# Low parts of weight slabs four to six, moved from GpSimd to VectorE inside three norms

## The chip, the cores and the metric

The kernel runs on one core of a Trainium2 chip. The metric is the device time of one execution in microseconds; three executions of the kernel before took 3517.63, 3519.49 and 3524.07 us, with a median of 3519.49 us. A profile is taken from one further execution.

## The reference, cut to what matters

Two transformer-like blocks run over 512 tokens of width 1024, in float32. The first has differential attention, a gated recurrence and a product-key expert layer. The second has four mixers: pooling, convolution, latent attention, pooling. Each mixer starts with a norm whose result meets a wide projection:

```
def rms_norm(x, g):
    y = xf * lax.rsqrt(jnp.mean(xf * xf, axis=-1, keepdims=True) + NORM_EPS)
    return (y * g.astype(jnp.float32)).astype(x.dtype)

def pool_mixer(xn, w_in, w_grp, scale, w_out):
    u, z = jnp.split(xn @ w_in, 2, axis=-1)      # w_in: 1024 x 4096
    ...
def conv_mixer(xn, w_in, conv_w, w_out):
    b, c, h, z = jnp.split(xn @ w_in, 4, axis=-1)  # w_in: 1024 x 8192
    ...
```

The change touches only how the first weights of `w_in` are prepared while the norm ahead of them runs, in the two pooling mixers and the convolution mixer.

## The kernel before, in words

Activations lie transposed: 128 channels on the partitions, 512 tokens along the free dimension, eight such pieces k = 0 to 7 for the width of 1024. Every float32 product is made of three matmuls in a reduced float32 format. A number is split into a high part (a rounded copy) and a low part (the number less its high part), and `product` (L264 to L269) sums low weight by high activation (L267), high weight by low activation (L268) and high by high (L269).

Weights come in slabs of 128 x 1024 numbers, 512 KB each. A slab feeds one output tile of `w_in`: eight products k = 0 to 7, so 24 matmuls of 512 columns. Four slab places are used in a ring (`RING = 4`), and four PSUM banks (`ring_banks`) take the output tiles in turn. For each slab SyncE issues the load once the slab four before it is used up; ScalarE writes the high part (`slab_high`, L1533); then GpSimd (`split_slab`, L826) or VectorE (`slab_low`, L2002) writes the low part over the loaded numbers. Which of the two makes a slab's low part is fixed in advance (`_low_counts`, L100), and TensorE waits on the counter of that engine (`slab_in`, L674). Before the change GpSimd makes the low parts of slabs 0 to 6 of `pin0`, `cin` and `pin1`, the input projections of the first pooling, the convolution and the last pooling mixer. VectorE makes those from slab 7 on.

While a norm runs, TensorE is kept busy with tiles 0 to 3 (`first_tiles`, L926). They use the activations before the norm's factor of each token is applied ("raw" parts); VectorE multiplies the factor into these results later (`scale_first`, L2061). Tile 4 is the first that takes the normed activations, from the tile `xx`. In its loop TensorE waits, for each k, until the low part of normed piece k is there (the semaphore `xnr`, L993).

On VectorE the order of the norm is written out by hand (`norm`, L2092 to L2105). For k = 0 to 7 it multiplies piece k by the gain and the token factor into one of three PSUM banks (L2099, the "normed piece k"), and then makes the low part of piece k-1 (`lo(k - 1)`, L2090), for which ScalarE has meanwhile made the high part (L1581). `scale_first` comes ahead of k = 0 (tiles 0 and 1), k = 3 (tile 2) and k = 6 (tile 3), and each waits for its tile to be done. `lo(7)` comes last. ScalarE's order in the same stretch is: result 0, high part of slab 4, result 1, high of pieces 0 to 2, high of slab 5, result 2, high of pieces 3 to 5, high of slab 6, result 3, high of pieces 6 and 7, high of slab 7. After the norm VectorE goes on with the mixer's own work, and makes the low parts of slabs 7, 8 and so on within it.

The latent attention's norm and the norm of the expert layer run through the same function, with their slabs split by GpSimd; they are not touched.

Of the kernel before, what the change touches and what calls it, by code (L numbers as in the profile page):

```python
# [74 lines left out]
def _starts(parts, at):  # L75
    out = {}
    for name, n in parts:
        out[name] = at
        at += n
    return out, at  # L80


SLAB_AT, N_FIRST = _starts(_FIRST, 0)
# [8 lines left out]
def _low_counts():  # L92

    n, counts, vector = [0, 0], {}, set()
    for name, start, size in [(x, SLAB_AT[x], k) for x, k in _FIRST] + [("u", U_AT, KEYS)] + [(x, SLAB_AT[x], k) for x, k in _SECOND]:
        if name == "sk":
            continue
        who = name in BY_VECTOR
        for slab in range(start, start + size):
            by_vector = (who and not (name in ("pin0", "cin", "pin1") and slab < start + 7) or  # L100
                         name == "u" and slab >= U_AT + AHEAD * TT)
            n[by_vector] += 1
            counts[slab] = n[by_vector]
            if by_vector:
                vector.add(slab)
    return counts, vector


LOW_N, VECTOR_SLABS = _low_counts()


# [135 lines left out]
FIRST_OF = dict(mix="ak", ffn="wq", pool0="pin0", conv="cin", mla="mlat", pool1="pin1")  # L247
# [12 lines left out]
def at(base, i, step):  # L260

    return base if i is None else i * step + base
# [35 lines left out]
def build(nc, a):  # L298

    with ExitStack() as ctx:  # L300
# [206 lines left out]
        def raw_parts(name, *columns):  # L507

            parts = [nc.alloc_sbuf_tensor_at(f"raw_{name}{i}", [P, n, T], F32R, offset=base + 4 * column)[:]
                     for i, (column, n) in enumerate(columns)]  # L510

            def raw(k):
                out = []
                for half in range(2):
                    x, n = half * KD + k, 0
                    for part, (_, size) in zip(parts, columns):
                        if n <= x < n + size:
                            out.append(part[:, x - n, :])
                        n += size
                return out  # L520
            return raw
# [5 lines left out]
            pool0=raw_parts("pool0", (place["vhi0"], KD), (place["gbuf"], 4), (place["ge"], 4)),  # L527
            conv=raw_parts("conv", (place["y_lo"], KD), (place["y_hi"], KD)),
            mla=raw_parts("mla", (place["cbuf"], 2 * KD)),
            pool1=raw_parts("pool1", (place["pooled_hi"] + 2 * T, KD), (place["zb"] + 2 * T, KD)))  # L530
# [121 lines left out]
        def slab(s):  # L652

            return whi[s % RING], wlo[s % RING]

        def normed(name, k):

            if name in STREAMED and name != "fin2":
                return psB[:, (0, 1)[k % 2] if name == "mla" else (0, 1, 3)[k % 3], :]
            return xn[:, k, 0:T]  # L660
# [8 lines left out]
        def slab_n(s):  # L669
            return s + 1 - 2 * (s > SLAB_AT["sk"])  # L670
# [146 lines left out]
        @block.gpsimd  # L817
        def _(pool):
            pool.memset(ones, 1.0).then_inc(s_ones, 1)
            pool.wait_ge(s_ones, 1)  # L820

            def split_slab(s, i=None):

                pool.wait_ge(whr, at(slab_n(s), i, RING))
                w_hi, w_lo = slab(s)
                pool.tensor_tensor(w_lo, slot[s % RING], w_hi.bitcast(F32), ALU.subtract).then_inc(split, 1)  # L826

            def split_slabs(s0, n):
                with pool.Fori(0, n // RING) as i:
                    for r in range(RING):  # L830
                        split_slab(s0 + r, i)
                for s in range(s0 + n // RING * RING, s0 + n):
                    split_slab(s)

            def split_v(b, gi):

                for r in range(4):
                    pool.wait_ge(p_vh, at(4 * b + r + 1, gi, 8))
                    pool.tensor_tensor(vlo[b][:, r, :], vbuf[b][:, r, :], vhi[b][:, r, :].bitcast(F32),  # L839
                                       ALU.subtract).then_inc(p_vs, 1)  # L840

            split_slabs(0, SLAB_AT["ri"])

            pool.wait_ge(s_rope, 2 * HEADS)
            pool.memset(pairT, 0.0).then_inc(g_z, 1)
            split_slabs(SLAB_AT["ri"], 4)
            pool.wait_ge(g_x, 1)
            pool.tensor_tensor(kd, kd, kk, ALU.mult).then_inc(g_q, 1)
            pool.wait_ge(g_x, 3)
            pool.tensor_tensor(qd, qd, q_rec, ALU.mult).then_inc(g_q, 1)  # L850
            split_slabs(SLAB_AT["wo"], SLAB_AT["sk"] - SLAB_AT["wo"])

            split_slabs(U_AT, AHEAD * TT)
            with pool.Fori(0, 16) as i:
                for b in range(2):
                    split_v(b, i)
            for name in ("pin0", "cin"):
                for x in range(7):
                    split_slab(SLAB_AT[name] + x)
            split_slabs(SLAB_AT["mlat"], SLAB_AT["pin1"] - SLAB_AT["mlat"])  # L860
            for x in range(7):
                split_slab(SLAB_AT["pin1"] + x)


# [1130 lines left out]
        def _(dve):  # L1995
            step = Steps(dve, own)

            def slab_low(s, i=None, per=RING):

                dve.wait_ge(whr, at(slab_n(s), i, per))  # L2000
                w_hi, w_lo = slab(s)
                dve.tensor_tensor(w_lo, slot[s % RING], w_hi.bitcast(F32), ALU.subtract).then_inc(split_v_, 1)  # L2002
# [60 lines left out]
            def norm(name, src, dst, g, meta=False, width=D):  # L2063

                k0, kn = NORM_AT[name], NORM_K[name]
                if name in STREAMED:
                    token_factors(name)
                    factor = psB[:, 2, :]
                else:
                    dve.wait_ge(squ, k0 + kn)  # L2070
                    w = T
                    if meta:
                        w = TM
                        dve.tensor_scalar(ms[:, T:TM], psB[:, 2, 0:M], 1.0 / width, EPS, ALU.mult, ALU.add)
                    dve.tensor_scalar(ms[:, 0:T], psB[:, 3, :], 1.0 / width, EPS, ALU.mult, ALU.add).then_inc(msr, 1)
                    newton(name, rstd[:, 0:w], w)
                    factor = rstd[:, 0:T]
                if NORM_I[name]:
                    dve.wait_ge(xnr, k0)
                wide = name in SPLIT_AT  # L2080

                def lo(k):

                    dve.wait_ge(xhi, SPLIT_AT[name] + k + 1)
                    if name.endswith("lat"):
                        x = k + QL * (name == "kvlat")
                        full, low, high = latn[:, x, :], lat_lo[:, x, :], lat_hi[:, x, :]
                    else:
                        full, low, high = normed(name, k), xlo[:, k, :], xh[:, k, :]
                    dve.tensor_tensor(low, full, high.bitcast(F32), ALU.subtract).then_inc(xnr, 1)  # L2090

                for k in range(kn):  # L2092
                    if name in FIRST_OF and k in (0, 3, 6):
                        for r in {0: (0, 1), 3: (2,), 6: (3,)}[k]:
                            scale_first(name, r)
                    banks = 2 if name == "mla" else 3
                    if name in STREAMED and wide and k >= banks:
                        dve.wait_ge(xnr, k0 + k - banks + 1)
                    dve.scalar_tensor_tensor(dst(k), src(k), g(k), factor, ALU.mult, ALU.mult).then_inc(xsc if wide else xnr, 1)  # L2099
                    if wide and k:  # L2100
                        lo(k - 1)
                if wide:
                    lo(kn - 1)
                for x in range(4, RAW_TILES.get(name, 0)):
                    scale_first(name, x)  # L2105
                if meta:
                    for k in range(kn):
                        ins = dve.scalar_tensor_tensor(xm[:, k, :], hM[:, k, :], g(k), rstd[:, T:TM], ALU.mult, ALU.mult)
                    ins.then_inc(xm_s, 1)
                    dve.wait_ge(xm_h, 1)  # L2110
                    dve.wait_ge(xm_s, 1)
                    dve.tensor_tensor(xmlo, xm[:, 0:KD, :], xmh.bitcast(F32), ALU.subtract).then_inc(xm_l, 1)
# [484 lines left out]
            cin = SLAB_AT["cin"]  # L2597
# [247 lines left out]
```

## Time and profile before

| | before |
|---|---|
| median of three runs | 3519.49 us |
| profiled execution | 3520.89 us |
| its span, first to last instruction | 3519.0 us |
| TensorE matmul busy | 3463.0 us, 98% of the span |
| TensorE weight load busy | 2835.1 us, 81% |
| VectorE busy | 2067.2 us, 59% |
| ScalarE busy | 1150.9 us, 33% |
| GpSimd busy | 755.2 us, 21% |
| mean granted TensorE clock | 0.992 of full speed |

The span counts from the first to the last instruction on the core; 1.89 us of the profiled execution's time lie around it. PE is TensorE's matmuls, PEld its weight loads, DVE is VectorE, ACT ScalarE, POOL GpSimd and SP SyncE. An engine's row in a timeline gives the idle time just before an instruction in brackets, with the instruction that ended it.

### The profile page before, as it was taken

What the parts mean: (1) busy time and instruction counts of PE and PEld (TensorE: products, weight loads), DVE (VectorE), ACT (ScalarE), POOL (GpSimd) and SP (SyncE); (2) the same over time, 40 slices, a digit from 0 to 9 for tenths busy, and PEclk for the clock granted to TensorE, in tenths of its full rate; (3) what the DMA queues carried; (4) which work ended last, traced back from release to release, by engine and by line L of the source; (5) the groups of instructions that cost most, each with busy time, mean ns of one, the idle gap of its engine ahead of it and who ended that gap; (6) DMA issues with size and microseconds to landing.
All of it is one profiled execution on the core that took longest, in us unless ns stands there. A gap on an engine that the chain in (4) does not pass through costs nothing.

```text
span 3519.0 us, 45525 instructions
## 1 busy us (share of the span) xinstructions
PE 3463.0 (98%) x17068; PEld 2835.1 (81%) x17068; DVE 2067.2 (59%) x3163; ACT 1150.9 (33%) x1558; POOL 755.2 (21%) x304
## 2 busy tenths in 40 slices
PE   8989999999999999999999999999999999999998
PEld 7767888888888888888888888888888777778887
DVE  3464639998888855555555576554444444445573
ACT  3244333344444432111111232233332434433322
POOL 3202335410000014444444300010000342132000
PEclk9999999999999999999999999999999999999999
DMA  3201234445555575444444322222232221122322
GB/s 121 66 13 49 83 100 144 144 130 193 177 183 188 174 239 198 191 191 191 191 191 191 126 96 96 91 100 96 97 99 95 92 91 49 37 66 93 99 89 91
DMA packets 143843, 435.30 MB, mean 124 GB/s; under 512 B 12000, under 2 KB 45024, under 8 KB 135392
## 3 DMA queue, kind: packets, MB, share of 16 engines
q1 hardware_dynamic: 143712, 433.47, 35.7%
q8 instruction: 92, 1.51, 0.2%
q14 instruction: 39, 0.32, 0.0%
HBM read 364.22 MB, written 69.21 MB: 123 GB/s over the span
## 4 chain that ended last, share of the span: by engine, by line
PE 48%; issue 38%; POOL 10%; DVE 2%; ACT 1%; DMA 0%; POOLq 0%; SPq 0%; DVEq 0%; ACTq 0%
PE ring_banks L267 14%; PE ring_banks L269 14%; PE ring_banks L268 14%; POOL vlo L839 6%; POOL wlo L826 4%; PE ring_banks L1474 1%; PE work_banks L1443 1%; PE work_banks L1446 1%; PE work_banks L1461 0%; PE work_banks L268 0%; PE work_banks L269 0%; PE work_banks L267 0%; PE ring_banks L1159 0%; ACT probs L1664 0%; PE work_banks L972 0%
## 5 line engine op out<-in xcount | busy, mean ns | idle before, releaser
L267 PE MATMUL ring_banks<-xx,wlo 128*128 128x512 f32 x2736 | 1077.2, 394 | 3.8 <-DVE wlo L2002 2.4
L269 PE MATMUL ring_banks<-xx,whi 128*128 128x512 f32 x2736 | 1067.6, 390 | 0.0
L268 PE MATMUL ring_banks<-xx,whi 128*128 128x512 f32 x2288 | 892.2, 390 | 0.1
L1533 ACT ACTIVATE whi<-slot 128x1024 fp32r<-128x1024 f32 x427 | 451.7, 1060 | 1015.7 <-DMA slot<-w 589.1
L826 POOL TENSOR_TENSOR wlo<-slot,whi 128x1024 fp32r<-128x1024 f32 x168 | 420.7, 2510 | 1425.1 <-ACT whi L1533 1425.0
L269 PEld LDWEIGHTS ring_banks<-xx,whi 128*128 128x128 f32 x2736 | 514.7, 188 | 109.1 <-issue 0.3
L267 PEld LDWEIGHTS ring_banks<-xx,wlo 128*128 128x128 f32 x2736 | 515.0, 188 | 108.5 <-issue 2.5
L839 POOL TENSOR_TENSOR vlo<-v,vhi 128x1024 fp32r<-128x1024 f32 x128 | 323.1, 2554 | 924.0 <-ACT vhi L1836 924.0
L268 PEld LDWEIGHTS ring_banks<-xx,whi 128*128 128x128 f32 x2288 | 430.7, 188 | 87.5 <-issue 0.2
L2002 DVE TENSOR_TENSOR wlo<-slot,whi 128x1024 fp32r<-128x1024 f32 x259 | 315.3, 1222 | 144.7 <-ACT whi L1533 134.6
L1836 ACT ACTIVATE vhi<-v 128x1024 fp32r<-128x1024 f32 x128 | 125.0, 1048 | 551.2 <-DMA v<-v 551.2
L2500 DVE TENSOR_TENSOR ge<-ge,gbuf 128x512 f32<-128x512 f32 x128 | 89.0, 695 | 328.2 <-DMA ge<-early 328.2
L267 PE MATMUL ring_banks<-ghi,vlo 128*128 128x512 f32 x512 | 199.5, 390 | 3.1 <-POOL vlo L839 2.3
L268 PE MATMUL ring_banks<-glo,vhi 128*128 128x512 f32 x512 | 199.2, 389 | 0.0
L269 PE MATMUL ring_banks<-ghi,vhi 128*128 128x512 f32 x512 | 199.2, 389 | 0.0
L267 PE MATMUL work_banks<-ghi,vlo 128*128 128x512 f32 x512 | 199.2, 389 | 0.0
L268 PE MATMUL work_banks<-glo,vhi 128*128 128x512 f32 x512 | 199.2, 389 | 0.0
L269 PE MATMUL work_banks<-ghi,vhi 128*128 128x512 f32 x512 | 199.2, 389 | 0.0
L2504 DVE TENSOR_TENSOR glo<-ge,ghi 128x512 fp32r<-128x512 f32 x128 | 153.0, 1195 | 4.4
L2476 DVE TENSOR_TENSOR oneI<-hits,gate 128x1024 bf16<-128x1024 bf16 x128 | 151.1, 1222 | 6.5
L2151 DVE TENSOR_TENSOR hT<-hT,ring_banks 128x512 f32<-128x512 f32 x40 | 27.4, 686 | 180.2 <-PE ring_banks L269 180.2
L1822 ACT ACTIVATE stage<-work_banks 128x512 f32<-128x512 f32 x128 | 130.2, 1096 | 0.0
(443 smaller groups left out, 4850.9 us busy)
## 6 DMA issues: line engine op xcount, KB each, us to landing
slot<-w SPq DMA_DIRECT2D x301, 512.0 KB, 3.5
slot<-u SPq DMA_DIRECT2D x128, 512.0 KB, 4.0
v<-v SPq DMA_DIRECT2D x32, 2048.0 KB, 11.6
early<-early SPq DMA_DIRECT2D x128, 256.0 KB, 4.0
gates<-stage SPq DMA_DIRECT2D x64, 512.0 KB, 5.2
gbuf<-gates SPq DMA_DIRECT2D x32, 1024.0 KB, 4.8
ge<-early SPq DMA_DIRECT2D x32, 1024.0 KB, 7.3
hT<-xT SPq DMA_DIRECT2D x8, 256.0 KB, 6.4
```

What stands on the lines that cost most here:

```text
L267: pe.matmul(out, w[1], x[0], start=start, stop=False)
L268: pe.matmul(out, w[0], x[1], start=False, stop=False)
L269: return pe.matmul(out, w[0], x[0], start=False, stop=stop)
L826: pool.tensor_tensor(w_lo, slot[s % RING], w_hi.bitcast(F32), ALU.subtract).then_inc(split, 1)
L839: pool.tensor_tensor(vlo[b][:, r, :], vbuf[b][:, r, :], vhi[b][:, r, :].bitcast(F32), ALU.subtract).then_inc(p_vs, 1)
L1533: act.activation(whi[s % RING], slot[s % RING], ACT.Copy).then_inc(whr, 1)
L1822: act.activation(stage[t % 2].rearrange("p g r t -> p (g r) t")[:, :, 4 * c:4 * c + 4] .rearrange("p j t -> p t j"), psB[:, q, :].rearrang ...
L1836: act.activation(vhi[b][:, r, :], vbuf[b][:, r, :], ACT.Copy).then_inc(p_vh, 1)
L2002: dve.tensor_tensor(w_lo, slot[s % RING], w_hi.bitcast(F32), ALU.subtract).then_inc(split_v_, 1)
L2476: ins = dve.tensor_tensor(oneI[:, part, b:b + BATCH, :], hits, row(gate_part), ALU.mult)
L2500: step(dve.tensor_tensor(weight, weight, gbuf[:, b, :, r, :], ALU.mult))
L2504: dve.tensor_tensor(glo[:, b, r, :].rearrange("p (t n) -> p t n", n=STAGE), weight, ghi[:, b, :, r, :].bitcast(F32), ALU.subtract).then_in ...
```

## The change

VectorE makes the low parts of slabs 4, 5 and 6 of `pin0`, `cin` and `pin1` in the norm itself: after pieces k = 2, 5 and 7 and the low part of the piece before. GpSimd makes those of slabs 0 to 3 only. The counts on which TensorE waits follow.

```diff
@@ _low_counts
-            by_vector = (who and not (name in ("pin0", "cin", "pin1") and slab < start + 7) or
+            by_vector = (who and not (name in ("pin0", "cin", "pin1") and slab < start + 4) or
@@ GpSimd
             for name in ("pin0", "cin"):
-                for x in range(7):
+                for x in range(4):
                     split_slab(SLAB_AT[name] + x)
             split_slabs(SLAB_AT["mlat"], SLAB_AT["pin1"] - SLAB_AT["mlat"])
-            for x in range(7):
+            for x in range(4):
                 split_slab(SLAB_AT["pin1"] + x)
@@ VectorE, norm, in the loop over k
                     if wide and k:
                         lo(k - 1)
+                    if name in ("pool0", "conv", "pool1") and k in (2, 5, 7):
+                        slab_low(SLAB_AT[FIRST_OF[name]] + 4 + k // 3)
                 if wide:
                     lo(kn - 1)
```

## Rows read from the trace of the kernel before

**Rows 1.** The page: the span, and TensorE's share.
```profile
span 3519.0 us, 45525 instructions
PE 3463.0 (98%) x17068; PEld 2835.1 (81%) x17068; DVE 2067.2 (59%) x3163; ACT 1150.9 (33%) x1558; POOL 755.2 (21%) x304
```

**Rows 2.** Busy time in three windows: length, PE, PEld, DVE, ACT, POOL, clock, DMA.
```profile
2024.00:2045.00 21.00, 21.00 (x95) 17.38 (x94) 18.42 (x33) 13.23 (x20) 7.24 (x3) 1.00 0.31 101
2330.00:2350.00 20.00, 20.00 (x90) 16.57 (x89) 15.97 (x26) 12.28 (x17) 7.23 (x3) 1.00 0.29 93
3208.00:3228.00 20.00, 20.00 (x89) 16.53 (x89) 15.94 (x28) 12.76 (x18) 7.22 (x3) 1.00 0.29 91
```

**Rows 3.** The page's groups: low parts of slabs on GpSimd and on VectorE.
```profile
L826 POOL TENSOR_TENSOR wlo<-slot,whi 128x1024 fp32r<-128x1024 f32 x168 | 420.7, 2510 | 1425.1 <-ACT whi L1533 1425.0
L2002 DVE TENSOR_TENSOR wlo<-slot,whi 128x1024 fp32r<-128x1024 f32 x259 | 315.3, 1222 | 144.7 <-ACT whi L1533 134.6
```

**Rows 4.** VectorE's timeline, first pooling norm and after: start, duration, instruction.
```profile
2028.22 0.75 DVE L2099 SCALAR_TENSOR_TENSOR work_banks<-hT,wfg,work_banks 128x512 f32<-128x512 f32 x1
...
2035.10 0.68 DVE L2090 TENSOR_TENSOR xx<-work_banks,xx 128x512 fp32r<-128x512 f32 x1
...
2036.35 1.45 DVE L2090 TENSOR_TENSOR xx<-work_banks,xx 128x512 fp32r<-128x512 f32 x2
...
2043.58 1.23 DVE L2002 TENSOR_TENSOR wlo<-slot,whi 128x1024 fp32r<-128x1024 f32 x1
2044.72 0.69 DVE L2538 TENSOR_TENSOR window<-upad 128x512 f32<-128x512 f32 x1
```

**Rows 5.** TensorE's timeline, tile 4 of the first pooling projection.
```profile
2037.00 0.39 PE L267 MATMUL ring_banks<-xx,wlo 128*128 128x512 f32 x1
...
2038.36 0.39 PE L267 MATMUL ring_banks<-xx,wlo 128*128 128x512 f32 x1
```

**Rows 6.** ScalarE's timeline, first pooling norm: the high part of slab 6.
```profile
2033.86 1.05 ACT L1533 ACTIVATE whi<-slot 128x1024 fp32r<-128x1024 f32 x1
```

**Rows 7.** VectorE's timeline, convolution norm.
```profile
2336.94 0.70 DVE L2061 TENSOR_TENSOR ring_banks<-ring_banks,rstd 128x512 f32<-128x512 f32 x1 [1.47 <-PE ring_banks L269]
...
2342.38 0.70 DVE L2061 TENSOR_TENSOR ring_banks<-ring_banks,rstd 128x512 f32<-128x512 f32 x1 [0.98 <-PE ring_banks L269]
...
2344.90 1.45 DVE L2090 TENSOR_TENSOR xx<-work_banks,xx 128x512 fp32r<-128x512 f32 x2
```

**Rows 8.** TensorE's timeline, tile 4 of the convolution projection, k = 7.
```profile
2346.94 0.39 PE L267 MATMUL ring_banks<-xx,wlo 128*128 128x512 f32 x1
```

**Rows 9.** VectorE's timeline, last pooling norm.
```profile
3214.83 0.70 DVE L2061 TENSOR_TENSOR ring_banks<-ring_banks,rstd 128x512 f32<-128x512 f32 x1 [0.74 <-PE ring_banks L269]
...
3220.27 0.70 DVE L2061 TENSOR_TENSOR ring_banks<-ring_banks,rstd 128x512 f32<-128x512 f32 x1 [0.98 <-PE ring_banks L269]
...
3222.79 1.45 DVE L2090 TENSOR_TENSOR xx<-work_banks,xx 128x512 fp32r<-128x512 f32 x2
```

**Rows 10.** TensorE's timeline, tile 4 of the last pooling projection, k = 7.
```profile
3224.83 0.39 PE L267 MATMUL ring_banks<-xx,wlo 128*128 128x512 f32 x1
```

**Rows 11.** VectorE, then TensorE: a restart after a wait, in latent attention.
```profile
3126.21 1.23 DVE L2707 TENSOR_TENSOR mz<-ring_banks,mz 128x1024 f32<-128x1024 f32 x1 [4.36 <-PE ring_banks L1474]
...
3127.49 0.50 PE L267 MATMUL ring_banks<-xx,wlo 128*128 128x512 f32 x1 [1.32 <-DVE mz L2707]
3127.83 0.40 PE L268 MATMUL ring_banks<-mz_lo,whi 128*128 128x512 f32 x1
```

**Rows 12.** VectorE beside GpSimd: one instruction, then one line, min/median/max ns.
```profile
2324.99 2.32 DVE L2019 TENSOR_TENSOR token_factor<-token_factor,token_mean 128x4 f32<-128x4 f32 x1
...
L2090 DVE TENSOR_TENSOR xx<-work_banks,xx x40: 681/684/692, 417.4 to 3223.5; 128x512 fp32r<-128x512 f32 x40
```

**Rows 13.** Busy time and granted clock in two broken stretches, columns as in rows 2.
```profile
150.00:160.00 10.00, 7.85 (x37) 5.24 (x36) 3.98 (x8) 5.67 (x11) 3.97 (x3) 1.00 0.32 105
230.00:240.00 10.00, 6.81 (x29) 5.24 (x29) 8.21 (x14) 3.87 (x8) 0.00 (x0) 0.64 0.00 0
```

## The prediction

> **What bounds the kernel now.** The page comes first: TensorE's matmuls fill 98% of a span of 3519.0 us [rows 1], so time can only be won or lost where TensorE waits, or is made to wait. The second view is the busy time by window, for the three norms that are edited. TensorE is busy all of 21.00, 20.00 and 20.00 us in them, though three GpSimd slab splits run in each (POOL 7.24, 7.23 and 7.22 us) [rows 2]. So GpSimd's low parts are early enough, and nothing that the change takes away is on the path. The third view is the two timelines laid side by side, VectorE's low parts of the normed pieces against TensorE's use of them: they show how much room is left. It is little. The last low part, of piece 7, ends at 2036.35 + 1.45 = 2037.80 in the first pooling norm, and TensorE starts on k = 7 at 2038.36 [rows 4, 5]: 0.56 us. In the convolution norm it is 2346.35 against 2346.94, 0.59 us [rows 7, 8], and in the last pooling norm 3224.24 against 3224.83, 0.59 us [rows 9, 10].
>
> **The change part by part.**
>
> *Removed.* Nine GpSimd subtractions, of 7.24 / 3 = 2.41 us each here (2.51 on average in the kernel [rows 3]). Nobody waits for them, so the credit is nothing. GpSimd's next slabs come a whole mixer later. Could GpSimd have held VectorE up, so that its absence shortens the norm? One row shows such a thing: a VectorE instruction on 128 x 4 numbers took 2.32 us beside GpSimd's splits of slabs 2 and 3 [rows 12], which stay where they are. The low parts of pieces never show it: 681 to 692 ns over 40 of them, with a GpSimd split beside some [rows 12]. I take nothing. The Trainium skill, page "SBUF — State Buffer", section "SBUF: two separate sides", says the same in rule form: the two engines share a port pair as an exclusive lock, and VectorE needs it when it has two SBUF inputs. The norm's instructions read one operand from PSUM, so by that rule too the relief is nothing, where a lock on each would have been worth microseconds; the trace agrees.
>
> *Added.* Nine VectorE subtractions of 128 x 1024. One lasts 1.22 us [rows 3], and the instruction behind it starts 2044.72 - 2043.58 = 1.14 us after it [rows 4], since the ends overlap. I charge 1.14; the ends are 1.14 and 1.28 (the duration plus some 0.06 us if the next one cannot overlap). What is queued behind: the remaining pieces, their low parts, `scale_first` of tiles 2 and 3, and the mixer's work. TensorE waits for the low parts, k by k.
>
> *First pooling norm.* From the third piece (2028.22) to the last low part VectorE has no idle gap: the 12 timeline rows between this one and the last two low parts carry no bracket [rows 4]. So the splits at k = 2 and k = 5 move everything behind by 2 x 1.14 = 2.28 us. The one at k = 7 costs less. The last two low parts take 1.45 us where the second would start 0.60 us after the first and end 0.68 later, 1.28 in all: `lo(7)` waits 0.17 us for ScalarE's high part, and the split fills that. So 1.14 - 0.17 = 0.97, and the last low part ends at 2037.80 + 2.28 + 0.97 = 2041.05. A restart after a wait: the release at 3126.21 + 1.23 = 3127.44, the matmul at 3127.49, the next 0.34 later instead of the usual 0.23 [rows 11] (six matmuls in 2038.36 - 2037.00 = 1.36 us [rows 5]); 0.05 + 0.11 = 0.16 us. TensorE is late by 2041.05 + 0.16 - 2038.36 = 2.85 us. It comes in steps: k = 5, due at 2037.00, has its low part at 2035.10 + 0.68 + 2.28 = 2038.06, so 1.22 us of the 2.85 are there first [rows 4, 5].
>
> *Convolution norm.* Here VectorE waits for tile 2 (1.47 us) and tile 3 (0.98 us) ahead of `scale_first` [rows 7]. The split at k = 2 stands just ahead of the first wait and the one at k = 5 just ahead of the second. With 0.08 us of overlap each, the first fits (1.14 below 1.55), and the second sticks out by 1.14 - 1.06 = 0.08. With 0.97 for k = 7 the last low part ends at 2346.35 + 0.08 + 0.97 = 2347.40, and TensorE is late by 2347.40 + 0.16 - 2346.94 = 0.62 us.
>
> *Last pooling norm.* The waits are 0.74 and 0.98 us [rows 9]. The first split sticks out by 1.14 - 0.82 = 0.32; the second adds 0.08, 0.40 in all. The last low part ends at 3224.24 + 0.40 + 0.97 = 3225.61, and TensorE is late by 3225.61 + 0.16 - 3224.83 = 0.94 us [rows 9, 10].
>
> *Covers.* The high parts that the splits need are ready: slab 6's in the first norm at 2033.86 + 1.05 = 2034.91 [rows 6], or some 1.2 us later once pushed by the split at k = 2, against a split at 2036.35 + 0.60 + 2.28 = 2039.2. Slab 4 is used from 2038.36 - 7 x 0.68 = 2033.6 and now ready at about 2028.22 + 1.26 + 1.23 = 2030.7; slabs 5 and 6 are used 5.4 us apart behind it, and their splits end some 3 and 4 us ahead. Slab 7's low part, at 2043.58 + 1.23 before [rows 4], comes 3.25 us later, 2048.1; tile 7 starts three tiles of 5.44 us behind tile 4, at 2049.9 plus the 2.85 us of stall. So no slab is late. If that cover went, each microsecond would be one of TensorE's. SyncE issues its loads when TensorE has freed a slab, hence later by the stall itself, and nothing new waits for them.
>
> *The sum.* 2.85 + 0.62 + 0.94 = 4.41 us, all on the path, since TensorE has nothing else to do in its order and no later wait of it is released by something that runs free of it. With 1.28 in place of 1.14 it is at most 9 x 0.14 = 1.3 more, 5.7. On the profiled execution's own time: 3520.89 + 4.41 = 3525.30 us (span 3523.4). The median of the runs shown is 1.40 us below that execution, so 3519.49 + 4.41 = 3523.9 us, 0.13% above before.
>
> **The rivals.**
>
> *The stall also lowers TensorE's clock (slower by over 0.2%).* The place is tile 4 of the first pooling projection, where the stall is longest. For it: in a stretch with 6.81 of 10 us busy the granted clock was 0.64, so some of it at the lower level of 1.2 GHz [rows 13]. Against it: a stretch with 7.85 of 10 us busy kept 1.00 [rows 13], and 2.85 us in 10 leave 7.15, between the two. The price of one such stretch is 10 x (1 - 0.64) = 3.6 us: 4.4 + 3.6 = 8.0, so 3527.5 us. It decides from 7.0 us (0.2%) on, thus with a single such drop.
>
> *The stalls are covered (no change).* If the low parts were not what TensorE waits for, or if VectorE's new work ran in gaps that the brackets hide, only 0 to 1 us would remain: 3519.5 to 3520.5. For it: in the convolution norm two of three splits do fall into gaps. Against: the first pooling norm has no gap, and L993 makes the wait plain.
>
> *GpSimd's split was on the path (faster).* Moving to the engine that takes 1.22 instead of 2.41 us would give up to 9 x 1.19 = 10.7 us back: 3508.8. Against it stand three windows without a single idle moment of TensorE [rows 2]. The Trainium skill, "GPSIMD Engine Reference", section "Engine selection", puts elementwise work on a tile on VectorE, GpSimd being about twice as slow with two inputs; the trace agrees on the ratio, but not that it matters here.
>
> **How the numbers follow.** Forecast 73%, clock 11%, covered 12%, faster 4%. About 0.2%, 7.0 us, is what a measurement of this kernel can tell from no change (the three runs span 6.4 us). The forecast's 4.4 to 5.7 us lie inside; I give 6 of its 73 to ending above 7.0, from an error in the overlaps or between medians. Slower: 11 + 6 = 17%. Faster: 3 of the 4%. Within: 80%. The range starts below the covered case, with the scatter of medians, at 3518.0, and ends above the clock case at 3529.0.
>
> **What would show it.** TensorE should show new waits for L2090 at L267: in steps of 1.2 to 2.9 us in all in the first pooling norm, about 0.6 in the convolution norm and 0.9 in the last. VectorE's L2002 should have 268 instructions, L826 159. The last low parts should end 3.25, 1.05 and 1.37 us later. Wrong would be: no wait of TensorE in these windows, a wait for `wlo`, a clock below 1.00 behind a stall, or L2090 rows much shorter than 684 ns.

## The result, and the profile after

The changed kernel takes 3527.07 us at the median of 20 runs (3523.54 to 3532.13), the kernel before 3522.48 us over its own 20 (3517.63 to 3527.11). The ratio of after to before is 1.0014, with a 95% interval of 1.0007 to 1.0020: 0.14% slower, some 4.6 to 4.9 us, below the 0.2% that was set as the bound. The forecast was 4.4 us slower, 0.13%. As a time the forecast was 3523.9 us, since it started from the median of three runs (3519.49); the median over 20 runs of the kernel before is 3.0 us higher, and with it the forecast would read 3526.9.

The page of the changed kernel: the span, the share of the engines, and the two groups that exchange nine instructions. Columns as in [rows 1, 3].

```profile
span 3526.8 us, 45525 instructions
PE 3470.1 (98%) x17068; PEld 2838.8 (80%) x17068; DVE 2075.9 (59%) x3172; ACT 1151.2 (33%) x1558; POOL 734.1 (21%) x295
L826 POOL TENSOR_TENSOR wlo<-slot,whi 128x1024 fp32r<-128x1024 f32 x159 | 399.8, 2520 | 1434.4 <-ACT whi L1533 1434.1
L2002 DVE TENSOR_TENSOR wlo<-slot,whi 128x1024 fp32r<-128x1024 f32 x268 | 326.1, 1222 | 142.8 <-ACT whi L1533 132.9
```

GpSimd loses 21 us of work, VectorE takes on 8.7 us, and the kernel gets slower. The waits of TensorE over the whole execution (in total, times, longest) have one wait that was not there before; the other entries agree within 0.2 us, but for one (7.2 for 9.3 us at `wT`, in the first block's attention, which the change doesn't touch):

```profile
PE ring_banks L267 <- DVE xx L2090: 3.0, 5, 0.9
```

Five waits for the low parts of normed pieces: three in the first pooling norm, one in each of the others. TensorE's timeline has them:

```profile
2040.76 0.50 PE L267 MATMUL ring_banks<-xx,wlo 128*128 128x512 f32 x1 [0.95 <-DVE xx L2090]
...
2042.02 0.50 PE L267 MATMUL ring_banks<-xx,wlo 128*128 128x512 f32 x1 [0.29 <-DVE xx L2090]
...
2043.75 0.50 PE L267 MATMUL ring_banks<-xx,wlo 128*128 128x512 f32 x1 [0.77 <-DVE xx L2090]
2044.08 0.40 PE L268 MATMUL ring_banks<-xx,whi 128*128 128x512 f32 x1
...
2352.94 0.50 PE L267 MATMUL ring_banks<-xx,wlo 128*128 128x512 f32 x1 [0.33 <-DVE xx L2090]
...
3231.74 0.50 PE L267 MATMUL ring_banks<-xx,wlo 128*128 128x512 f32 x1 [0.63 <-DVE xx L2090]
```

They stand at k = 5, 6 and 7 in the first norm and at k = 7 in the two others. The brackets sum to 3.0 us and understate the loss, in two ways. Each counts from the modelled end of the matmul before, which is 0.39 us long while one starts every 0.23 us: 0.16 us more for each wait. And the matmul behind a waiting one starts 0.33 us after it (2044.08 - 2043.75) and not 0.23, as in [rows 11]: 0.10 to 0.11 us more. 3.0 + 5 x 0.27 = 4.35 us.

VectorE's timeline in the first pooling norm, with the three new splits and the low parts of the last two pieces ([rows 4] before):

```profile
2032.14 1.21 DVE L2002 TENSOR_TENSOR wlo<-slot,whi 128x1024 fp32r<-128x1024 f32 x1
2033.27 0.69 DVE L2061 TENSOR_TENSOR ring_banks<-ring_banks,rstd 128x512 f32<-128x512 f32 x1
...
2037.64 1.21 DVE L2002 TENSOR_TENSOR wlo<-slot,whi 128x1024 fp32r<-128x1024 f32 x1
...
2041.28 0.68 DVE L2090 TENSOR_TENSOR xx<-work_banks,xx 128x512 fp32r<-128x512 f32 x1
2041.88 1.21 DVE L2002 TENSOR_TENSOR wlo<-slot,whi 128x1024 fp32r<-128x1024 f32 x1
2043.02 0.68 DVE L2090 TENSOR_TENSOR xx<-work_banks,xx 128x512 fp32r<-128x512 f32 x1
```

The next instruction starts 1.13 to 1.14 us behind a split. The last low part ends at 2043.70 and TensorE starts at 2043.75.

The profiled executions differ by 7.8 us in span, more than 4.4. To see what belongs to the change, cut each trace at an instruction that all kernels have: the first one of the token factor in each norm (L2032; its line moves by a few in the others), and the last addition of a tile to `hT`. Before:

```profile
2015.49 0.16 DVE L2032 TENSOR_SCALAR token_mean<-work_banks 128x4 f32<-128x4 f32 x1 [10.48 <-PE work_banks L922]
...
2324.17 0.16 DVE L2032 TENSOR_SCALAR token_mean<-work_banks 128x4 f32<-128x4 f32 x1 [2.82 <-PE work_banks L875]
...
2762.12 0.16 DVE L2032 TENSOR_SCALAR token_mean<-work_banks 128x4 f32<-128x4 f32 x1 [2.90 <-PE work_banks L875]
...
3202.05 0.16 DVE L2032 TENSOR_SCALAR token_mean<-work_banks 128x4 f32<-128x4 f32 x1 [2.74 <-PE work_banks L875]
...
3504.41 0.69 DVE L2151 TENSOR_TENSOR hT<-hT,ring_banks 128x512 f32<-128x512 f32 x1 [8.45 <-PE ring_banks L269]
```

And after:

```profile
2018.14 0.16 DVE L2032 TENSOR_SCALAR token_mean<-work_banks 128x4 f32<-128x4 f32 x1 [10.46 <-PE work_banks L922]
...
2329.70 0.16 DVE L2032 TENSOR_SCALAR token_mean<-work_banks 128x4 f32<-128x4 f32 x1 [2.82 <-PE work_banks L875]
...
2768.25 0.16 DVE L2032 TENSOR_SCALAR token_mean<-work_banks 128x4 f32<-128x4 f32 x1 [2.90 <-PE work_banks L875]
...
3208.16 0.16 DVE L2032 TENSOR_SCALAR token_mean<-work_banks 128x4 f32<-128x4 f32 x1 [2.74 <-PE work_banks L875]
...
3511.47 0.69 DVE L2153 TENSOR_TENSOR hT<-hT,ring_banks 128x512 f32<-128x512 f32 x1 [8.45 <-PE ring_banks L269]
```

The differences of neighbouring rows are the lengths of four stages. All traces of this study, as the difference to before in us (the length itself for before):

| kernel | start to first cut | A: first pooling | B: convolution | C: latent attention | D: last pooling | A to D |
|---|---|---|---|---|---|---|
| before | 2015.49 | 308.68 | 437.95 | 439.93 | 302.36 | 1488.92 |
| after | +2.65 | +2.88 | +0.60 | -0.02 | +0.95 | +4.41 |
| first norm alone | +3.10 | +2.86 | -0.01 | +0.11 | +0.10 | +3.06 |
| splits left out | -3.80 | -0.02 | +0.18 | +0.39 | +0.19 | +0.74 |
| splits behind the norm | +1.70 | +0.09 | +0.26 | 0.00 | +0.19 | +0.54 |
| one more subtraction | +4.22 | +4.37 | +1.45 | +0.28 | +2.20 | +8.30 |
| three more, first norm | +1.76 | +6.88 | +0.66 | +0.09 | +1.00 | +8.63 |
| slab 3 on VectorE | -0.78 | -0.05 | -0.85 | -0.79 | -0.84 | -2.53 |

The first column holds unchanged code and scatters over 8 us (2011.69 to 2019.71); so does what lies behind the last cut, over 1.4 us. That is where the rest of the 7.8 us is: 2.65 + 4.41 + 0.74. The stages behind the first cut repeat to about 0.4 us (column C in the kernels that leave it alone: -0.02 to +0.39). Nearly all of this scatter is one wait: at the head of B, C and D TensorE waits for the norm's token factor. In C, before and in the kernel of experiment 2:

```profile
2765.42 1.16 PE L891 MATMUL work_banks<-const,token_factor 128*128 128x128 f32 x8 [0.58 <-DVE token_factor L2021]
...
2762.15 1.16 PE L897 MATMUL work_banks<-const,token_factor 128*128 128x128 f32 x8 [0.94 <-DVE token_factor L2027]
```

The wait is 0.60, 0.58 and 0.60 us long in B, C and D before, and 0.78, 0.94 and 0.80 in experiment 2, whose stages are longer by 0.18, 0.39 and 0.19. Over B to D it is 0.74 us longer there, 0.39 in experiment 3, 0.25 in experiment 1, 0.43 in experiment 4, 0.16 in experiment 5 and 0.08 shorter in the changed kernel. With it taken off, the sum A to D is 0.00 for "splits left out", 0.15 for "splits behind the norm" and 4.49 for the change. What makes this wait longer in one trace than in another is not shown. So one trace tells a difference in a stage that 20 runs of the whole kernel tell only just.

### The profile page after: what moved, and what is told of

Same layout as the page of the kernel before. It is cut to its first block, busy times and chain, and to the rows that moved or that the text cites. A ratio compares the mean times of both kernels' runs of the same rounds, so it can differ in the third digit from the quotient of the medians.

```text
span 3526.8 us, 45525 instructions
## 1 busy us (share of the span) xinstructions
PE 3470.1 (98%) x17068; PEld 2838.8 (80%) x17068; DVE 2075.9 (59%) x3172; ACT 1151.2 (33%) x1558; POOL 734.1 (21%) x295
## 4 chain that ended last, share of the span: by engine, by line
PE 47%; issue 38%; POOL 10%; DVE 3%; ACT 1%; DMA 0%; POOLq 0%; SPq 0%; DVEq 0%; ACTq 0%
PE ring_banks L267 14%; PE ring_banks L269 13%; PE ring_banks L268 13%; POOL vlo L839 6%; POOL wlo L826 4%; PE ring_banks L1474 1%; PE work_banks L1443 1%; PE work_banks L1446 1%; PE work_banks L1461 0%; DVE xx L2090 0%; PE work_banks L268 0%; PE work_banks L269 0%; PE work_banks L267 0%; DVE work_banks L2099 0%; PE ring_banks L1159 0%
## 5 line engine op out<-in xcount | busy, mean ns | idle before, releaser
L826 POOL TENSOR_TENSOR wlo<-slot,whi 128x1024 fp32r<-128x1024 f32 x159 | 399.8, 2520 | 1434.4 <-ACT whi L1533 1434.1
L2002 DVE TENSOR_TENSOR wlo<-slot,whi 128x1024 fp32r<-128x1024 f32 x268 | 326.1, 1222 | 142.8 <-ACT whi L1533 132.9
```

## The experiments

**1. The first pooling norm alone.** Only `pin0` gets the changed split; the convolution and the last pooling norm stay as before.

```diff
-            by_vector = (who and not (name in ("pin0", "cin", "pin1") and slab < start + 7) or
+            by_vector = (who and not (name in ("pin0", "cin", "pin1") and slab < start + (4 if name == "pin0" else 7)) or
...
-                for x in range(7):
+                for x in range(4 if name == "pin0" else 7):
                     split_slab(SLAB_AT[name] + x)
...
+                    if name == "pool0" and k in (2, 5, 7):
+                        slab_low(SLAB_AT[FIRST_OF[name]] + 4 + k // 3)
```

> Only the first pooling norm is changed; convolution and last pooling norms are as before. Theory (VectorE's chain is what TensorE's tile 4 waits for, and each norm has its own price): TensorE waits in tile 4 of the first pooling projection, 2.85 us in all, and nowhere else anew; time 2.85 us (0.08%) above before. Rival (the loss is spread evenly, or comes from something outside the norms): about a third of the change's 4.6 us, 1.5 us, or no new wait in the trace.

Measured: 3526.22 us against 3522.67, a ratio of 1.0007 (0.9998 to 1.0015), an interval that holds both 1 and the 2.85 us expected; the stages decide. The trace has stage A 2.86 us longer, B, C and D within 0.11 us, and this one new wait for another engine in TensorE's list:

```profile
PE ring_banks L267 <- DVE xx L2090: 2.0, 3, 1.0
```

The norms add up independently: 2.86 here, and the change has 0.60 and 0.95 more in B and D. An even spread is out.

**2. The removal without the addition.** Nobody makes the low parts of slabs 4 to 6; TensorE waits for the high part and takes it in place of the low, so these tiles lack the product of low weight and high activation, with as many matmuls as before.

```diff
+            if s in LEFT_OUT:
+                eng.wait_ge(whr, slab_n(s))
+                return
...
-            return whi[s % RING], wlo[s % RING]
+            return whi[s % RING], whi[s % RING] if s in LEFT_OUT else wlo[s % RING]
...
-                for x in range(7):
+                for x in range(4):
                     split_slab(SLAB_AT[name] + x)
```

> Nobody makes the low parts of slabs 4, 5 and 6 of the three projections; TensorE waits for their high parts and uses the high part twice, so these tiles lack their low-weight product. This is the change's removal without its addition. Theory (GpSimd's splits were hidden): 0 us against before, within 0.5 us in the trace's stages. Rival (GpSimd's splits were on the path or held VectorE up): faster than before, by up to 10.7 us if all of them were on it, and shorter norm instructions.

Measured: 3522.99 us against 3522.67, a ratio of 1.0003 (0.9994 to 1.0012). Stage A is 308.66 us against 308.68. Three windows over the norms, columns as in [rows 2]:

```profile
2020.00:2042.00 22.00, 22.00 (x98) 18.23 (x98) 19.39 (x34) 13.81 (x20) 0.00 (x0) 1.00 0.31 97
2326.00:2348.00 22.00, 22.00 (x99) 18.21 (x98) 17.90 (x28) 12.26 (x17) 0.00 (x0) 1.00 0.31 96
3204.00:3226.00 22.00, 22.00 (x99) 18.20 (x98) 17.84 (x32) 12.75 (x18) 0.00 (x0) 1.00 0.29 95
```

GpSimd does nothing there, TensorE is as full as before. Taking the splits from GpSimd gives 0.02 us in A and nothing in B and D, where the factor's wait accounts for the 0.18 and 0.19 us. The norm's instructions did not get shorter either: the low parts of normed pieces have a median of 686 ns, and 684 before [rows 12]. The rival in which the splits were on the path has fallen.

**3. The same work, behind the norm.** GpSimd keeps slab 4; VectorE makes slabs 5 and 6 behind `lo(7)`.

The counts and GpSimd's ranges go from 4 to 5 with it. Against the changed kernel:

```diff
-                    if name in ("pool0", "conv", "pool1") and k in (2, 5, 7):
-                        slab_low(SLAB_AT[FIRST_OF[name]] + 4 + k // 3)
                 if wide:
                     lo(kn - 1)
+                if name in ("pool0", "conv", "pool1"):
+                    for x in (5, 6):
+                        slab_low(SLAB_AT[FIRST_OF[name]] + x)
```

> GpSimd keeps slab 4; VectorE makes slabs 5 and 6 directly behind the last low part of the norm, so no normed piece is pushed. Theory (the place in VectorE's order costs, not the work): no wait for low parts of pieces; slab 5 is ready within 0.1 us of tile 5's start, so at most 0.1 us of wait per norm; 0 to 0.3 us against before. Rival (VectorE's added work costs wherever it stands, two thirds of the 4.6 us): about 3 us slower.

Measured: 3524.49 us against 3522.67, a ratio of 1.0003 (0.9994 to 1.0012). The stages have +0.09, +0.26, 0.00 and +0.19 us, and TensorE's waits have no entry for `xx`. VectorE's timeline of the first pooling norm:

```profile
2038.05 1.46 DVE L2090 TENSOR_TENSOR xx<-work_banks,xx 128x512 fp32r<-128x512 f32 x2
2039.42 2.35 DVE L2002 TENSOR_TENSOR wlo<-slot,whi 128x1024 fp32r<-128x1024 f32 x2
2041.69 0.69 DVE L2541 TENSOR_TENSOR window<-upad 128x512 f32<-128x512 f32 x1
```

Two thirds of the work cost 0.54 us in all, of which 0.39 is the factor's wait, where the even rival asked for 3. The interval of whole runs, which reaches 4 us, does not rule that rival out; the stages do. What costs is the place in VectorE's order, ahead of low parts that have 0.6 us of room.

**4. One more subtraction in each norm.** The change, and behind the split at k = 2 a subtraction of the same size whose result nobody reads.

```diff
...
                         slab_low(SLAB_AT[FIRST_OF[name]] + 4 + k // 3)
+                        if k == 2:
+                            dve.tensor_tensor(scratch, hT[:, 0:2, :], hT[:, 2:4, :], ALU.subtract)
```

> The change with one further VectorE subtraction of 128 x 1024 into unused space behind the slab at k = 2 of each of the three norms. Theory (each 1.14 us pushes the last low part less what a gap takes): stalls 3.99 us in the first pooling norm (from 2.85), 1.35 in the convolution norm (from 0.62), 2.08 in the last (from 0.94); 7.4 us against before, 3.0 against the change. Rival (the granted clock falls at longer stalls): a clock below 1.00 behind them and some 3.6 us more, 11 us. Rival (gaps still cover): no more than the change's 4.6 us.

Measured: 3532.28 us against 3522.67, a ratio of 1.0026 (1.0017 to 1.0035), 9.2 us. By stages 4.37, 1.45 and 2.20 us, against 3.99, 1.35 and 2.08 expected. The gaps cover what was worked out and no more: in B and D the factor's wait is 0.11 and 0.13 us longer than before, which is the excess. The 0.38 us over in stage A are the clock. Windows of 2 us, columns as in [rows 2], the granted clock behind GpSimd's figures:

```profile
2040.00:2042.00 2.00, 1.45 (x7) 0.72 (x5) 2.00 (x3) 1.42 (x2) 0.00 (x0) 1.00 0.46 188
2042.00:2044.00 2.00, 0.53 (x2) 0.49 (x3) 2.00 (x5) 1.20 (x2) 0.00 (x0) 0.96 0.00 0
2044.00:2046.00 2.00, 2.00 (x5) 0.93 (x4) 2.00 (x4) 1.54 (x2) 0.00 (x0) 0.50 0.00 0
2046.00:2048.00 2.00, 1.92 (x6) 1.32 (x6) 1.93 (x5) 0.00 (x0) 0.00 (x0) 0.69 0.00 0
2048.00:2050.00 2.00, 2.00 (x10) 1.63 (x10) 1.86 (x5) 0.60 (x1) 0.00 (x0) 1.00 0.50 121
```

TensorE had 0.53 of 2 us busy, with 2.03 us of idle time in one piece, then ran 2 us at 0.50 (the level of 1.2 GHz) and was back at 1.00 by 2048. By the three windows below 1.00 it was at the lower level for some (0.08 + 1.00 + 0.62) / 0.5 = 3.4 us. The price can be read from TensorE's own rows:

```profile
2046.46 0.80 PE L267 MATMUL ring_banks<-xx,wlo 128*128 128x512 f32 x1
2047.05 0.48 PE L268 MATMUL ring_banks<-xx,whi 128*128 128x512 f32 x1
2047.38 0.39 PE L269 MATMUL ring_banks<-xx,whi 128*128 128x512 f32 x1
2047.60 0.39 PE L267 MATMUL ring_banks<-xx,wlo 128*128 128x512 f32 x1
```

The first is k = 7, which starts 0.06 us behind the end of its low part (2045.70 + 0.70 on VectorE) although its row has no bracket. The next starts come after 0.59 and 0.33 us, where a restart at full clock has 0.33 and 0.23: 0.36 us lost. Ahead of 2046.46 the low clock costs nothing, since each k starts with its low part and the three matmuls of a k, slow as they are, fit in between.

In the changed kernel the same place keeps its clock:

```profile
2040.00:2042.00 2.00, 0.96 (x3) 0.48 (x3) 2.00 (x5) 1.28 (x4) 0.00 (x0) 1.00 0.00 0
2042.00:2044.00 2.00, 1.21 (x4) 0.74 (x5) 2.00 (x3) 0.95 (x1) 0.00 (x0) 1.00 0.00 0
```

So the clock rival does not hold for the change, and does hold one subtraction further on. It costs 0.36 us, not the 3.6 us of the prediction: all but the last 0.8 us of the slow stretch lies ahead of the last low part, and VectorE sets the pace there.

**5. Three more in the first norm.** As in 4, but three in the first pooling norm alone, each waiting for the one before.

```diff
...
+                        for _ in range(3 if k == 2 and name == "pool0" else 0):
+                            step(dve.tensor_tensor(scratch, hT[:, 0:2, :], hT[:, 2:4, :], ALU.subtract))
+                            step.wait()
```

> The change with three further subtractions of 128 x 1024 into unused space on VectorE in the first pooling norm alone, each waiting for the one before, behind the slab at k = 2; the other two norms as changed. Each adds 1.22 us and some 0.06 for the wait: 3.8 us more of stall there, 2.85 + 3.8 = 6.7 us. Theory with the clock unmoved: this stage 6.7 us longer than before. With the clock falling in the stall, as the granted 0.50 at one stretch of 2 us in the run with one extra subtraction suggests: a stretch at 0.50 that begins inside the wait, 0.4 to 2 us more, 7.1 to 8.7 us. In all 8.2 to 10.3 us above before. Rival (a fall costs a whole 10 us at 0.64): 10.3 us in this stage.

Measured: 3531.28 us against 3521.51, a ratio of 1.0022 (1.0012 to 1.0031), 7.7 us by that ratio and 9.8 between the medians; by stages 6.88, 0.66 and 1.00 us, 8.6 us with C, inside the 8.2 to 10.3 expected. B and D repeat the change's 0.60 and 0.95, so the first norm's longer stall reaches no later stage. VectorE's three take 3.73 us:

```profile
2032.37 3.73 DVE L2106 TENSOR_TENSOR scratch<-hT 128x1024 f32<-128x1024 f32 x3
...
2045.89 0.68 DVE L2091 TENSOR_TENSOR xx<-work_banks,xx 128x512 fp32r<-128x512 f32 x1
```

The last low part ends at 2046.57, and TensorE's k = 7 would have been due at 2038.36 + 1.76 = 2040.12; with 0.16 for the restart this is 6.61 us of stall, and stage A has 6.88. The granted clock was again 0.50 in one window of 2 us (2044 to 2046) and 0.69 in the next. So the clock took 0.27 us, less than the 0.4 to 2 us expected, and stage A fell short of the 7.1 to 8.7 us expected for a falling clock: the reading in 4, that the low clock hides in the stall, stands, and its price did not grow with the stall. The rival with 10.3 us in this stage has fallen.

**6. A slab the other way round.** The traces show a loss next to the change: in three norms GpSimd splits slabs 2 and 3 just as VectorE works out the token factor. Before, GpSimd:

```profile
2322.55 4.73 POOL L826 TENSOR_TENSOR wlo<-slot,whi 128x1024 fp32r<-128x1024 f32 x2 [6.09 <-ACT whi L1533]
```

It ends at 2327.28, and the VectorE instruction on 128 x 4 numbers that started at 2324.99 ends at 2327.31 [rows 12]. TensorE then waits for the factor. The edit, on the kernel before: VectorE makes slab 3 behind the factor, where it waits for TensorE.

```diff
+                         name in ("cin", "mlat", "pin1") and slab == start + 3)
...
                     token_newton(name).then_inc(n_f, 1)
+                if name in ("conv", "mla", "pool1"):
+                    slab_low(SLAB_AT[FIRST_OF[name]] + 3)
```

> The kernel before, with one slab per norm moved the other way round: in the convolution, latent attention and last pooling norms VectorE makes the low part of slab 3, directly behind the token factor, where it waits 1.25 us for TensorE's spread of the factor anyway; GpSimd keeps slabs 4 to 6. Before, GpSimd's splits of slabs 2 and 3 run back to back over the token factor and one small VectorE instruction takes 2.3 us, and TensorE waits 0.6 us for the factor. Theory: the 2.3 us instruction falls to 0.16, the wait of TensorE goes, 0.8 us per norm, 2.4 us in all (0.07%), no new wait. Rival (GpSimd holds VectorE at any time): VectorE's subtraction is stretched and the gain is gone, 0 us.

Measured: 3519.65 us against 3521.51, a ratio of 0.9996 (0.9987 to 1.0005). By stages -0.85, -0.79 and -0.84 us where the edit works, -0.05 where it does not: 2.5 us. VectorE in the convolution norm:

```profile
2323.78 0.32 DVE L2021 SCALAR_TENSOR_TENSOR token_factor<-token_root 128x4 f32<-128x4 f32 x1 [0.27 <-ACT token_root L1554]
2324.13 0.16 DVE L2023 TENSOR_TENSOR token_factor<-token_factor,token_mean 128x4 f32<-128x4 f32 x1
2324.33 0.17 DVE L2025 SCALAR_TENSOR_TENSOR token_factor<-token_factor,token_root 128x4 f32<-128x4 f32 x1
2324.41 1.22 DVE L2006 TENSOR_TENSOR wlo<-slot,whi 128x1024 fp32r<-128x1024 f32 x1
2327.07 0.69 DVE L2056 COPY rstd<-work_banks 128x512 f32<-128x512 f32 x1 [1.44 <-PE work_banks L895]
```

The 2.32 us instruction has become 0.16 us, and the split of 1.22 us lies in a wait that remains 1.44 us long behind it. TensorE's waits for the token factor fall from four with 2.9 us in all to one with 1.2 us, ahead of the final norm; before, the other three were those at the head of B, C and D. GpSimd is idle from 2324.08 to 2330.15 in this trace, so whether a VectorE split beside a GpSimd split would be stretched is not shown. By the stages this kernel beats both; the time of whole runs cannot tell it from the kernel before, since its interval holds 1.

## Why the prediction was right

*Removed, credit nothing.* Right. Without any split of slabs 4 to 6 stage A changes by 0.02 us (experiment 2).

*1.14 us for each added split.* Right, and the upper end of 1.28 was not needed: 1.13 to 1.14 between the starts in the trace after. Ahead of the last low part it was 0.97, since the wait for ScalarE's high part is filled; the low parts of pieces 6 and 7 now start 1.74 us apart (2043.02 - 2041.28), which is 0.60 + 1.14.

*First pooling norm, 2.85 us.* Stage A has 2.88, and 2.86 with this norm alone. The last low part was forecast at 2041.05; it ends at 2043.70, in a trace that runs 2.65 us late up to there: 2041.05.

*Convolution norm, 0.62 us.* 0.60. The first gap took its split: 0.34 us of the wait for tile 2 remain, where 1.47 - 1.14 = 0.33 were to be expected ([rows 7] before):

```profile
2340.89 1.22 DVE L2002 TENSOR_TENSOR wlo<-slot,whi 128x1024 fp32r<-128x1024 f32 x1
2342.45 0.70 DVE L2061 TENSOR_TENSOR ring_banks<-ring_banks,rstd 128x512 f32<-128x512 f32 x1 [0.34 <-PE ring_banks L269]
```

*Last pooling norm, 0.94 us.* 0.95.

*The sum.* 4.41 us forecast, 4.41 by the stages. That both digits agree is luck, as a stage repeats to 0.4 us, and with the factor's wait taken off the change has 4.49; the three terms and their order are not luck. The upper end of the range for a split took 0.06 us for a next instruction that cannot overlap; no run shows that much: three splits in a row that wait for each other take 3.73 us, 3 x 1.22 and 0.07. On the profiled execution the prediction gave 3525.3 us; it took 3528.6, since unchanged code ran 2.65 us longer ahead of the first cut and 0.74 behind the last.

*No slab late.* Right: no wait for `wlo` was added. Slab 7's low part was to be ready at 2048.1 and ends at 2049.48 + 1.22 = 2050.70, less 2.65 is 2048.05.

*The rivals.* "Covered" fell by the five waits, "GpSimd on the path" by experiment 2. The clock rival was mis-sized. That the clock did not fall in the change came out as forecast, but the argument left it open, as 7.15 lay between its two rows. Its price, 3.6 us, came from a broken stretch of 10 us in which TensorE was busy for 6.81 [rows 13], and charged every microsecond below full clock as if TensorE had worked all of it. By the same reckoning experiment 4 would have lost 0.08 + 1.00 + 0.62 = 1.70 us; it lost 0.36, since the low clock falls into a stall that is set by VectorE. The prediction's point that the case goes above 0.2% "with a single such drop" was thus wrong: 4.4 + 0.4 would have stayed within.

*The relief of GpSimd's hold on VectorE.* Weighed at nothing inside the norm, which holds: the low parts last as long in experiment 2 as before. The same hold costs 0.8 us in each of three norms just ahead of it, which the prediction saw in a row [rows 12] and set aside because the change leaves it alone. The Trainium skill, "SBUF — State Buffer", section "Who interferes with whom", says that a VectorE instruction with two SBUF inputs contends with a GpSimd one that reads SBUF, and that the order of issue decides who blocks. The trace agrees: the small instruction, both of whose inputs lie in SBUF, ends 0.03 us behind GpSimd's split, and with that split gone it lasts 0.16 us.

## What to carry to other kernels

Moving work to the engine that does it in half the time gains nothing where nobody waits for it, and costs where it is put ahead of a result with less room than the work takes: compare each result's end with its first use before choosing a place, and put the work behind the last such result or into a bracketed wait. To judge a change of a few microseconds, cut both traces at the same instructions and compare stage by stage. And look at tiny instructions with a long duration, and for an instruction of another engine that ends with them: here that pair was worth 0.8 us in each of three norms.

## What the runs showed of the hardware

Four things were not expected. A fall of TensorE's granted clock to the lower level for some 3.4 us cost 0.3 to 0.4 us only, because most of it came within a stall; the changed kernel, with 0.96 and 1.21 of 2 us busy in neighbouring windows and no idle time over 0.95 us in one piece there, kept 1.00, and the two with idle times of 2.03 and 2.01 us did not. VectorE starts an instruction behind a 1.22 us one after 1.13 to 1.14 us when nothing between them holds it up, also where the second has a wait on another engine that is already satisfied (2032.14 to 2033.27 in the changed kernel). An instruction on 128 x 4 numbers that takes 0.16 us took 2.32 us beside a GpSimd split and ended 0.03 us behind it. And run-to-run differences of this kernel sit ahead of the first pooling norm (8 us over eight traces), while the 1490 us behind it repeat to under 1 us, and to about 0.1 to 0.2 with TensorE's wait for the token factor taken off.
